# Layer 1's modulation moved from layer 0's down phase into its gate-up phase, in halves, with a weight ring of five

**Trace summary.** One profiled execution on the slowest core, in us unless ns is written; L12 is line 12 of the kernel. 1 busy time (PEld: TensorE's weight loads), 2 busy tenths in 40 slices (PEclk: granted clock), 3 DMA queues, 4 the chain that ended last, 5 costly groups with the idle time before them and its releaser, 6 DMA issues.

```text
span 3411.0 us, 49405 instructions
## 1 busy us (share of the span) xinstructions
PE 3207.2 (94%) x20482; PEld 2902.6 (85%) x20482; DVE 1959.9 (57%) x3055; ACT 1185.4 (35%) x1940; POOL 491.7 (14%) x374
## 2 busy tenths in 40 slices
PE   5999999999699999987989999999997999999999
PEld 4998766669599999987979987666696999999999
DVE  5894745547865555489645947455416555554432
ACT  3222445552432232232132224455525322223321
POOL 0010322222011111101000103222220111111000
PEclk7997999999799999999999979899998999999999
DMA  6310000015222222377531100000210222223642
GB/s 262 97 36 1 12 5 5 3 74 189 85 72 77 78 78 78 122 245 258 161 118 47 36 1 13 4 5 3 81 72 33 90 61 76 78 78 127 191 143 98
DMA packets 98670, 280.76 MB, mean 82 GB/s; under 512 B 9424, under 2 KB 12944, under 8 KB 93968
## 3 DMA queue, kind: packets, MB, share of 16 engines
q1 hardware_dynamic: 91536, 252.44, 22.2%
q0 software_dynamic: 6912, 25.17, 2.6%
HBM read 227.60 MB, written 49.98 MB: 81 GB/s over the span
## 4 chain that ended last, share of the span: by engine, by line
PE 77%; DVE 13%; ACT 4%; DMA 4%; issue 2%; POOL 0%; SPq 0%; DVEq 0%; ACTq 0%
PE ps L1391 28%; PE ps L913 11%; PE ps L1422 10%; PE ps L1304 7%; DVE dots L2670 3%; DVE dots_o L2489 2%; PE ps L1269 2%; PE ps L1138 2%; PE ps L1291 2%; PE ps L1290 2%; PE ps L1292 2%; DMA wada_f<-wada_c 2%; PE ps L1080 1%; PE ps L1040 1%; DVE pmx L2379 1%
## 5 line engine op out<-in xcount | busy, mean ns | idle before, releaser
L1391 PE MATMUL ps<-t_low,wr 128*128 128x288 f32 x4224 | 582.4, 300 | 20.7 <-ACT diag L1860 10.8
L1391 PEld LDWEIGHTS ps<-t_low,wr 128*128 128x128 f32 x4224 | 576.6, 192 | 22.0 <-issue 16.6
L1391 PE MATMUL ps<-t_up,wr 128*128 128x288 f32 x3168 | 440.1, 300 | 19.1 <-DVE t_up L2517 10.8
L1391 PEld LDWEIGHTS ps<-t_up,wr 128*128 128x128 f32 x3168 | 432.5, 192 | 24.0 <-issue 14.7
L913 PE MATMUL ps<-a_hi,w_halves 128*128 128x384 f32 x1992 | 411.9, 338 | 13.9 <-DVE a_lo L2034 6.2
L1422 PE MATMUL ps<-gs_low,wr 128*128 128x288 f32 x2688 | 367.6, 298 | 22.3 <-DVE z L2659 10.2
L1422 PEld LDWEIGHTS ps<-gs_low,wr 128*128 128x128 f32 x2688 | 360.9, 190 | 28.2 <-DVE wr L2637 13.9
L913 PEld LDWEIGHTS ps<-a_hi,w_halves 128*128 128x128 f32 x1992 | 349.2, 188 | 24.7 <-DVE a_lo L2034 8.1
L2379 DVE TENSOR_REDUCE pmx<-ps 128x1 f32<-128x384 f32 (+1 forms) x400 | 213.7, 542 | 175.3 <-PE ps L1269 171.4
L1304 PE MATMUL ps<-pt,va 128*128 128x512 f32 (+1 forms) x608 | 302.2, 579 | 0.0
L2465 DVE TENSOR_TENSOR wr<-z,wr 128x512 fp32r<-128x512 f32 x228 | 181.9, 799 | 187.9 <-ACT wr L1809 187.9
(11 more groups left out here) (308 smaller groups left out, 4518.2 us busy)
## 6 DMA issues: line engine op xcount, KB each, us to landing
f_raw<-wdn SPq DMA_DIRECT2D x176, 256.0 KB, 3.7
acts<-z SPq DMA_DIRECT2D x44, 576.0 KB, 7.1
f_raw<-wgu SPq DMA_DIRECT2D x24, 1024.0 KB, 6.0
wada_f<-wada_c POOLq DMA_DIRECT2D x48, 512.0 KB, 3.9
z<-wgu SPq DMA_DIRECT2D x20, 1024.0 KB, 6.4
w_raw<-win SPq DMA_DIRECT2D x32, 512.0 KB, 3.8
gs_low<-acts SPq DMA_DIRECT2D x56, 288.0 KB, 3.4
wada_o<-wada_b SPq DMA_DIRECT2D x24, 512.0 KB, 4.3
```

Source lines behind the costliest of these rows:

```text
L1391: mm = MM(ps[:, bank + j, 0:QC], wr[:, SLOT[i], w, ks], t[:, a, k, j * QC:(j + 1) * QC], start=(first and k == 0 and n == 0), stop=(k == K ...
```

**Starting point.**

- time, median of 3 runs: 3413.62 us (3413.15 to 3416.41)
- profiled execution, its own time: 3412.83 us
- its span: 3411.0 us
- mean granted TensorE clock: 0.957 of full speed
- TensorE matmul busy: 3207.2 us, 94%
- VectorE busy: 1959.9 us, 57%
- ScalarE busy: 1185.4 us, 35%
- GpSimd busy: 491.7 us, 14%

**Task.**

```python
def trunk_layer(x, cond, p, ctx):
    sh1, sc1, g1, sh2, sc2, g2 = jnp.split(jax.nn.silu(cond) @ p['w_ada'] + p['b_ada'], 6, axis=-1)
    h = rmsnorm(x, p['norm1_g']) * (1 + sc1) + sh1
    ...
    x = x + g1 * mix
    h2 = rmsnorm(x, p['norm2_g']) * (1 + sc2) + sh2
    gu = h2 @ p['ffn_w_gu']
    x = x + g2 * ((jax.nn.silu(gu[..., :D_FF]) * gu[..., D_FF:]) @ p['ffn_w_down'])
    return x, (ckv, krope, st_f, st_b)
```

**Patch.** Layer 1's modulation is made during steps 2 to 21 of layer 0's gate-up phase. It is split along the contraction: 48 items for the first 512 rows of the matrix and, with the condition loaded again for the other rows, 48 that add to them. Each item is two reductions over 512 elements. Five places in VectorE's order of a step take one item each (`extra`). The halves of the matrix are loaded into two buffers from SyncE's queue, between weight loads and stores. Their buffers take the place of two weight slots, so from step 1 on the ring has five slots, in gate-up and in down, in both layers. ScalarE's and VectorE's orders in the gate-up loop are rewritten: weights 7, 3 and 4 of a step are now made in that step, and 1, 6, 5 and 2 one step ahead. VectorE makes the first two low parts of the down phase before the last evictions of gate-up. Left out of the diff below are call sites that only rename a slot and the moved definitions of `d_low`, `g_low`.

```diff
-        crow_f = sb("crow_f", [P, 2, D_MODEL], F32, s8)
-        wada_f = sb("wada_f", [P, 2, D_MODEL], F32, s8)
-        dots = sb("dots", [P, D_MODEL], mybir.dt.bfloat16, s8)
+        s8.close()
+        s8 = ExitStack()
+        sb("s10_at", [P, 2 * KC * P + 3 * 2 * KH * HALF + 5 * 2 * KH * P], F32, s8)
+        crow_f = sb("crow_f", [P, 2, KH * P], F32, s8)
+        wada_f = sb("wada_f", [P, 2, KH * P], F32, s8)
...
-        SLOT = {i: n for n, i in enumerate(ORDERS[1])}
+        RING = 5
+
+        def w_slot(f, i):
+
+            return order_of(0).index(i) if f == 0 else (nth(f, i) - 8) % RING
+
+        def d_slot(st):
+
+            return (7 * (FC - 1) + st) % RING
+
+        def slot_free(n):
+
+            return n + (1 if n < RING else 8 - RING)
...
+        ITEMS = 2 * 48
+
+        def items_at(f, place):
+
+            if 2 <= f <= 11:
+                n = 5 * (f - 2) + place
+                return (n,) if n < ITEMS // 2 else ()
+            n = ITEMS // 2 + 5 * (f - 12) + place - 1
+            return (n,) if f >= 12 and ITEMS // 2 <= n < ITEMS else ()
...
+                def load_half(n):
+
+                    h, m = n // 48, n % 48
+                    if n % 48 == 0:
+                        if h:
+                            sp.wait_ge(adao_used.sem, LATE + n)
+                        else:
+                            sp.wait_ge(f_pr.sem, f_pr.at(l, 7))
+                        sp.dma_start(crow_f[:, :, :], crow_d[:, :, h * KH * P:(h + 1) * KH * P]).then_inc(crow_o_in.sem, 16)
+                    elif n >= 2:
+                        sp.wait_ge(adao_used.sem, LATE + n - 1)
+                    sp.dma_start(wada_f[:, n % 2], wada_c[:, m, h * KH * P:(h + 1) * KH * P]).then_inc(next_in[n % 2].sem, 16)
+
                 for f in range(FC):
 
                     if f >= 1 and f + 2 < FC:
                         sp.wait_ge(f_wlo.sem, f_wlo.at(l, low_nth(f, 4)))
                         load_raw(f + 2)
-                    if f:
-                        store(f - 1)
+                    for place in range(5):
+                        if l + 1 < DEPTH:
+                            for n in items_at(f, place):
+                                if n + 2 < ITEMS:
+                                    load_half(n + 2)
+                        if f and place == 0:
+                            store(f - 1)
+                    if f == 1 and l + 1 < DEPTH:
+                        load_half(0)
+                        load_half(1)
...
-                            sp.dma_start(crow_f[:, :, :], crow_d).then_inc(crow_o_in.sem, 16)
...
+                                mm = MM(ps[:, bank + j, 0:QC], wr[:, w_slot(f, i), w, ks], t[:, a, k, j * QC:(j + 1) * QC],
...
-                        act.wait_ge(f_pr.sem, f_pr.at(l, nth(f - 1, i)))
-                    A(wr[:, SLOT[i], 0, :], src, ACT.Copy).then_inc(f_whi.sem, 1)
+                        act.wait_ge(f_pr.sem, f_pr.at(l, slot_free(nth(f, i) - 8)))
+                    A(wr[:, w_slot(f, i), 0, :], src, ACT.Copy).then_inc(f_whi.sem, 1)
...
-                for i in order_of(1)[1:6]:
+                for i in (6, 5, 2):
...
-                    if st >= 4:
-                        act.wait_ge(f_pr.sem, f_pr.at(l, 7 * FC + st - 3))
-                    else:
-                        act.wait_ge(f_pr.sem, f_pr.at(l, nth(FC - 1, ORDERS[1][st])))
-                    A(wr[:, st % 4, 0, :], d_raw(st), ACT.Copy).then_inc(f_whi.sem, 1)
+                    act.wait_ge(f_pr.sem, f_pr.at(l, slot_free(7 * (FC - 1) + st)))
+                    A(wr[:, d_slot(st), 0, :], d_raw(st), ACT.Copy).then_inc(f_whi.sem, 1)
...
-                    weight_high(f, 4)
+                    weight_high(f, 7)
                     silu2(f - 1)
                     copy_a(f)
+                    weight_high(f, 3)
+                    weight_high(f, 4)
+                    copy_d(f)
                     if following:
                         weight_high(f + 1, 1)
+                    silu1(f)
+                    if following:
                         weight_high(f + 1, 6)
-                    copy_d(f)
+                    if l + 1 < DEPTH and f in (1, 11):
+                        act.wait_ge(crow_o_in.sem, 32 if f == 1 else 48)
+                        A(crow_f[:, :, :], crow_f[:, :, :], ACT.Silu).then_inc(crow_o_ok.sem, 1)
                     if following:
                         weight_high(f + 1, 5)
-                    silu1(f)
-                    if following:
-                        for i in (2, 7, 3):
-                            weight_high(f + 1, i)
+                        weight_high(f + 1, 2)
 
                 for st in range(STEPS_D):
                     d_high(st)
-                    if st == 8 and l + 1 < DEPTH:
-                        act.wait_ge(crow_o_in.sem, 32)
-                        A(crow_f[:, :, :], crow_f[:, :, :], ACT.Silu).then_inc(crow_o_ok.sem, 1)
...
+                def next_modulation(n):
+
+                    h, m = n // 48, n % 48
+                    if n == 0:
+                        dve.wait_ge(vec_in.sem, vec_in.at(l + 1, 16))
+                    if m == 0:
+                        dve.wait_ge(crow_o_ok.sem, 2 + h)
+                    dve.wait_ge(next_in[n % 2].sem, 16 * (n // 2 + 1))
+                    for s in range(2):
+                        if s:
+                            own.settle()
+                        else:
+                            dve.wait_ge(adao_used.sem, LATE + n)
+                        at0 = mods[:, l + 1, m, s:s + 1] if h else vecs[:, V_BADA + m:V_BADA + m + 1]
+                        ins = V.tensor_tensor_reduce(z[:, :, KH * P:HALF], wada_f[:, n % 2, :].rearrange("p (c n) -> p c n", c=KC),
+                                                     crow_f[:, s, :].rearrange("p (c n) -> p c n", c=KC), 1.0, at0,
+                                                     ALU.mult, ALU.add, mods[:, l + 1, m, s:s + 1])
+                        if s:
+                            ins.then_inc(adao_used.sem, 1)
+                        else:
+                            own.inc(ins)
+
+                def extra(f, place):
+
+                    if l + 1 < DEPTH:
+                        for n in items_at(f, place):
+                            next_modulation(n)
...
-                weight_low(1, 7)
-                weight_low(1, 3)
+                def d_low(st):
+
+                    dve.wait_ge(f_whi.sem, f_whi.at(l, d_nth(st) - 28))
+                    TT(wr[:, d_slot(st), 1, :], d_raw(st), wr[:, d_slot(st), 0, :].bitcast(F32), ALU.subtract).then_inc(f_wlo.sem, 1)
+
+                def g_low(n):
+
+                    t = g_slot(n)
+                    dve.wait_ge(f_whi.sem, f_whi.at(l, g_nth(n) - 28))
+                    TT(t[:, 1, :], t[:, 1, :].bitcast(F32), t[:, 0, :].bitcast(F32), ALU.subtract).then_inc(f_wlo.sem, 1)
+
+                def down_lows(st):
+
+                    d_low(st)
+                    if st < FC:
+                        g_low(st)
+                    elif FC + 2 <= st < 2 * FC + 2:
+                        g_low(st - 2)
+
                 for f in range(1, FC):
                     following = f + 1 < FC
                     up1(f - 1)
+                    weight_low(f, 7)
+                    extra(f, 0)
+                    weight_low(f, 3)
+                    middle(f)
                     weight_low(f, 4)
+                    extra(f, 1)
                     if following:
                         weight_low(f + 1, 1)
                         weight_sums(f + 1, 0)
-                    middle(f)
+                    extra(f, 2)
                     if following:
                         weight_low(f + 1, 6)
-                        weight_low(f + 1, 5)
-                        weight_low(f + 1, 2)
                         weight_sums(f + 1, 1)
+                    else:
+                        down_lows(0)
                     upper(f)
                     if following:
-                        weight_low(f + 1, 7)
+                        weight_low(f + 1, 5)
+                    else:
+                        down_lows(1)
+                    extra(f, 3)
                     gate2(f)
                     if following:
-                        weight_low(f + 1, 3)
-
-                def d_low(st):
-
-                    dve.wait_ge(f_whi.sem, f_whi.at(l, d_nth(st) - 28))
-                    TT(wr[:, st % 4, 1, :], d_raw(st), wr[:, st % 4, 0, :].bitcast(F32), ALU.subtract).then_inc(f_wlo.sem, 1)
...
-                def next_modulation(m):
-
-                    if m == 0:
-                        dve.wait_ge(vec_in.sem, vec_in.at(l + 1, 16))
-                        dve.wait_ge(crow_o_ok.sem, 2)
-                    dve.wait_ge(next_in[m % 2].sem, 16 * (m // 2 + 1))
-                    for s in range(2):
-                        own.settle()
-                        own.inc(V.tensor_tensor_reduce(dots[:, :], wada_f[:, m % 2, :], crow_f[:, s, :], 1.0, vecs[:, V_BADA + m:V_BADA + m + 1],
```

(105 more changed lines are left out.)

**Effect.** The edit saved 1.0% of the run time.

The kernel takes 3379.77 us after the change (median of 4 runs, 3375.01 to 3385.8) against 3414.74 us before (median of 4): a ratio of 0.9898, 95% interval 0.9877 to 0.9919, or 35 us less. The profiled execution took 3384.03 us with a span of 3382.2 us, 28.8 us less than the span before.

A forecast was written before the change was run, and what follows sets the result against it. The prediction took TensorE to bound the kernel where the change acts. Its sum was 3413.6 - 47.5 (gain in layer 0's down phase) + 22 (price in its gate-up) = 3388 us, 80% range 3364 to 3414.

The forecast's parts named there:

- 47.5 us: Gain in layer 0's down phase, which should become like layer 1's: (324 + 33) products x 0.133 us = 47.5 us.
- The price: Layer 0's gate-up: VectorE cycle about 23.2 us, loss 0.9 us a step, 18 us over 20 steps, taken as 22.
- five items of 1.65 us: Layer 0's gate-up: each half reduction estimated at 0.75 us, 1.65 us with its two waits, 8.3 us a step.
- 12.3 us of work: VectorE's present work in a gate-up step of layer 0, beside which the items add 8.3 us, making 20.6 us.
- about 2.5 us of standing for the third half matrix: Layer 0's gate-up: VectorE waits about 2.5 us each step, the half being requested behind the 1 MB weight load.
- The 3.7 us taken for a 256 KB transfer alone: Time assumed for a 256 KB transfer by itself, beside 6.0 to 6.4 us for the 1 MB weight load.
- The 4 us added for jitter: Layer 0's gate-up: the loss of 18 us over 20 steps was taken as 22 us, with some jitter.
- The strongest case against: Layer 0's gate-up: waits for half matrices and weights exceed TensorE's slack by 2.6 us a step, 52 us; kernel 3418 us.

**Why the prediction was right.**

**The main cause: layer 1's modulation no longer keeps VectorE busy in layer 0's down phase.** That phase shrank from 331.3 to 281.7 us, 49.6 us, and it now runs at the pace of layer 1's: 1,540 products in 205 us, where it had 1,213 and layer 1's like stretch 1,537. Before, TensorE waited for 38 us between 1405 and 1735 us, always for VectorE; now it has no wait there. The prediction took 47.5 us, from the products that the two layers' down phases got through in equal stretches. That count was a good way to size it, because it holds the idle time and the lower clock in one number: the granted clock of the stretch rose from 0.95 to 1.00 together with the end of the waits. With the ring of five and the new orders alone, and the modulation left where it was, the phase took 325.2 us and the kernel 3405.64 us, 6 us less than before. So about 43 of the 49.6 us come from the move, and some 6 from the parts beside it, which the prediction had put at nothing. The move also took the loads of the matrix out of the phase (DMA share 0.42 instead of 0.75 in the stretch); how much of VectorE's lateness was due to loads and not to its own reductions was not tried.

**The price, 22 us forecast and 20.6 us in the profiled run, came out by the mechanism that was forecast, a VectorE cycle longer than TensorE's.** The step of the prediction was: five items of 1.65 us beside 12.3 us of work make 20.6 us, about 2.5 us of standing for the third half matrix make VectorE's cycle 23.2 us against TensorE's 22.3, and that loses 0.9 us in each of 20 steps, 18 us, taken as 22 for jitter. Measured: VectorE's cycle in a long step is 23.66 us, of which it works for 20.4 (short gaps included), and stands 1.8 for the third half and 1.5 for a weight that ScalarE makes. A half reduction takes 752 ns (0.75 estimated). TensorE waits in 15 steps, about 1.05 us each time, for VectorE to free the PSUM bank of the next step's second product; these steps take 23.6 to 24.1 us instead of 22.4, about 20 us more in all.

**What was off are terms of that sum, and that they nearly cancel is luck.** The prediction left out GpSimd: each of its two operations in a step holds up one VectorE operation, from about 0.75 to 1.9 us, so that 2.3 of the 20.4 us are hold-ups. One of the two was in the 12.3 us already, as this line of the kernel before shows; the other was not, and without it the work would have come to 19.2 us where 20.6 was forecast.

```profile
1109.20 1.91 DVE L2465 TENSOR_TENSOR wr<-z,wr 128x512 fp32r<-128x512 f32 x1
```

The wait for ScalarE's weight, 1.5 us, was put at nothing. The third half cost 1.9 us in the mean of 17 waits (32.3 us) instead of 2.5, for the reason given: its request stands behind the 1 MB weight load. The 3.7 us taken for a 256 KB transfer alone were the median of the weight loads of the down phases, not of a load alone; the halves landed after 2.7 us in the median. The 4 us added for jitter had no row behind them.

**That the stall needs both the wait and the hold-ups was shown by taking out each.** With GpSimd's operations cut to 8 elements no reduction took over 754 ns and the wait for the third half stayed at 31.9 us, yet gate-up took 519.2 us against 518.5 before the change. With the third half requested ahead of the weight load, and so ahead of SyncE's wait for a low part of VectorE, the hold-ups stayed, and gate-up took 517.2 us. VectorE's cycle accounts for both: less 2.3 us it would be 21.3 us, less 1.8 us it would be 21.9 us, 1.1 and 0.5 us under TensorE's 22.4; measured, VectorE then waited for TensorE, 1.2 and 0.7 us a step. VectorE's busy share alone does not show the stall: it was 83 of 100 us where TensorE stalled and 86 of 100 with the half requested first, where it did not.

Of the rule behind the hold-ups the Trainium skill has, in its page "SBUF — State Buffer", section "Who interferes with whom", that VectorE and GpSimd share a pair of SBUF ports, which is an exclusive lock, and that a VectorE operation with two inputs in SBUF contends for it with a GpSimd operation that reads SBUF. The traces agree: 1.92 us for a reduction that began beside a GpSimd operation, 0.75 us for the others. The Trainium skill says in "DMA: Bandwidth & Descriptors", section "Queues, rings and completion order", that each DMA engine takes the descriptors of a queue in order. The trace agrees: 6.4 us to landing behind the weight load, 2.7 us as the median.

**The strongest case against**, 2.6 us or more of stall in each step, needed more than twice the 1.05 us that TensorE waited in 15 of the 20 steps. With the half requested first the whole price goes, and the kernel takes 3361.92 us.

**What stays open.** The timed gain of 35 us is larger than the profiled one of 28.8 us, and than the 25.5 us of the forecast. Two of the four executions after the change took about 3375 us, at a mean granted clock of 0.960 and 0.961, and two 3384 to 3386, at 0.957 and 0.958; only one of the longer was traced. Fewer long steps may be behind this, but they cannot be the only source of such a spread: with GpSimd's operations cut, where TensorE hardly stalls, the executions ran from 3356.1 us at 0.962 to 3367.6 us at 0.957. What makes the spread is not known. Which of the parts beside the move gives the 6 us in the down phase was not tried.

**What to carry to other kernels.**

Size a gain by comparing the stage with a like stage that lacks the work, in instructions done per stretch: that counts idle time and clock together. When work is put into an engine's idle time, don't add up its busy time alone; add up its whole cycle, with every wait that stays in it and every hold-up by a neighbouring engine, and compare it with the cycle of the leading engine. A small load that is wanted soon goes ahead of a large one that is wanted late in the same queue, and ahead of the wait that the large one needs: that change of order was worth the whole price here.

**What the runs showed of the hardware that was not expected.**

- A GpSimd operation over 576 elements (1.4 to 1.8 us) lengthened the VectorE reduction or subtraction that began beside it from 0.7 to 1.9 us; at 8 elements it did not, the longest reduction was 754 ns.
- TensorE at a granted clock of 1.00 is not always at one pace: layer 0's gate-up had 752 products in 100 us in the kernel before and with the half requested first, and 771 in one run of the kernel with the ring alone, all of them with TensorE busy throughout. The cause is not known.
- A delay settles into a steady loss: once VectorE was late, steps of 23.6 to 24.1 us followed one another. One row of them ended at 1207 us, where a step had fewer items, and the next began after the next late half matrix, at 1260 us. The late half is requested only behind VectorE's own low part of weight 4 (ended at 1100.95, requests at 1100.98 and 1101.35), so being late brings no earlier data.
